# Two attentions of a transformer layer issued as one run of steps, with the dense products around them placed beside the steps

**Profile.** How to read it: one execution, slowest core, us unless ns; L and a number is a source line. 1 busy time by engine, 2 the same in 40 slices (tenths; PEclk the granted TensorE clock), 3 DMA queues, 4 the chain that set the end, 5 groups by cost and what they waited for, 6 DMA issues and landing times.

```text
span 3231.8 us, 44838 instructions
## 1 busy us (share of the span) xinstructions
PE 3073.6 (95%) x14188; PEld 2426.3 (75%) x14188; DVE 1299.0 (40%) x2259; ACT 729.8 (23%) x1486; POOL 2184.9 (68%) x3028
## 2 busy tenths in 40 slices
PE   5999999999989999999997879999999999999998
PEld 4667888888767688888885657778887776778886
DVE  4554343222465533534245454432224554442223
ACT  4422111010343111211023343310002333320101
POOL 5456778787864577888783326677878444777875
PEclk8999999999999999999998899999999999999999
DMA  4112223222321122222221102222222112222222
GB/s 155 65 67 79 98 98 105 97 98 98 122 80 66 66 98 96 97 98 98 98 101 51 56 33 82 85 92 98 98 98 98 55 58 69 95 79 98 96 98 87
DMA packets 77772, 282.88 MB, mean 88 GB/s; under 512 B 8624, under 2 KB 9136, under 8 KB 76848
## 3 DMA queue, kind: packets, MB, share of 16 engines
q1 hardware_dynamic: 74160, 267.31, 24.0%
q10 hardware_dynamic: 3456, 13.50, 1.2%
HBM read 278.68 MB, written 2.10 MB: 87 GB/s over the span
## 4 chain that ended last, share of the span: by engine, by line
PE 87%; DVE 7%; ACT 2%; issue 2%; DMA 0%; DVEq 0%; ACTq 0%; SPq 0%
PE pa L595 43%; PE pd L595 37%; PE pd L762 2%; PE po L787 1%; PE pa L624 1%; ACT work L186 1%; DVE pair L190 1%; PE pa L770 1%; DVE work L194 1%; DVE work L210 1%; DVE qk L190 1%; DVE t L190 1%; PE pd L806 1%; PE pd L658 1%; DVE work L190 0%
## 5 line engine op out<-in xcount | busy, mean ns | idle before, releaser
L551 POOL TENSOR_TENSOR w_lo<-w_raw,w_hi 128x256 fp32r<-128x256 f32 x2016 | 1561.6, 805 | 42.0
L546 POOL TENSOR_SCALAR w_hi<-w_raw 128x512 fp32r<-128x512 f32 x1008 | 625.1, 639 | 976.8 <-PE pa L595 597.6
L595 PE MATMUL pa<-h_hi,w_hi 128*128 128x512 f32 x1888 | 760.6, 403 | 21.8 <-issue 20.5
L595 PE MATMUL pa<-h_lo,w_hi 128*128 128x512 f32 x1888 | 743.8, 394 | 0.0
L595 PE MATMUL pa<-h_hi,w_lo 128*128 128x512 f32 x1888 | 743.6, 394 | 0.0
L595 PEld LDWEIGHTS pa<-h_hi,w_hi 128*128 128x128 f32 x1888 | 360.2, 191 | 124.6 <-issue 48.1
L595 PEld LDWEIGHTS pa<-h_lo,w_hi 128*128 128x128 f32 x1888 | 360.0, 191 | 77.6 <-issue 4.9
L595 PEld LDWEIGHTS pa<-h_hi,w_lo 128*128 128x128 f32 x1888 | 359.2, 190 | 77.2
L595 PE MATMUL pd<-b_hi,w_hi 128*128 128x512 f32 x1024 | 400.7, 391 | 5.7 <-DVE po L190 2.5
L595 PE MATMUL pd<-b_hi,w_lo 128*128 128x512 f32 x1024 | 398.7, 389 | 0.0
L595 PE MATMUL pd<-b_lo,w_hi 128*128 128x512 f32 x1024 | 398.7, 389 | 0.0
(11 more groups left out here) (169 smaller groups left out, 3235.2 us busy)
## 6 DMA issues: line engine op xcount, KB each, us to landing
w_raw<-in_w SPq DMA_DIRECT2D x504, 512.0 KB, 3.2
mrg<-in_mem ACTq DMA_DIRECT2D x4, 1024.0 KB, 4.9
mrg<-in_nabias ACTq DMA_DIRECT2D x2, 2048.0 KB, 8.3
x_res<-in_x SPq DMA_DIRECT2D x8, 256.0 KB, 5.4
out_y<-mrg ACTq DMA_DIRECT2D x8, 256.0 KB, 2.1
vbuf<-in_count ACTq DMA_DIRECT2D x2, 512.0 KB, 4.1
b_all<-in_delta ACTq DMA_DIRECT2D x2, 448.0 KB, 4.1
rope<-in_rope SPq DMA_DIRECT2D x1, 512.0 KB, 10.4
```

The source lines that it names most:

```text
L546: ins = nc.gpsimd.tensor_scalar(w_hi[:, j, half], raw[:, j % RR, half], 1.0, 1.0, ALU.mult, ALU.mult)
L551: ins = nc.gpsimd.tensor_tensor(w_lo[:, j, part], raw[:, j % RR, part], w_hi[:, j, part].bitcast(F32), ALU.subtract)
L595: ins = mm(out, a, b, start=(first and k == 0 and e == 0), stop=(last and k == k_n - 1 and e == 2))
```

**Starting point.**

| | us |
|---|---|
| median of 3 runs | 3235.96 |
| lowest and highest | 3231.57 and 3242.11 |
| the profiled execution | 3233.59 |
| its span in the trace | 3231.8 |
| TensorE busy (PE) | 3073.6, 95% of the span |
| GpSimd busy (POOL) | 2184.9, 68% |
| VectorE busy (DVE) | 1299.0, 40% |
| ScalarE busy (ACT) | 729.8, 23% |
| TensorE on the chain that ended last | 87% of the span |

**Task.**

```python
def even_mixer(h, positions, w_in, sinks, q_norm, w_uq, kv_norm, w_ukv, w_out):
    z = h @ w_in                                        # 512 x 1024 by 1024 x 1440
    qa, ka, va, cq, ckv, kr = jnp.split(z, EVEN_SPLITS, axis=-1)
    qa, ka = rope(qa ..., positions), rope(ka ..., positions)       # 8 heads and 2 heads of 64
    oa, _ = banded_attention(qa, ka, va, SWA_WINDOW - 1, sink=sinks)
    qb = (rms_norm_2(cq, q_norm) @ w_uq)                # from rank 384: 8 heads of 64 + 32
    q_nope, q_rope = jnp.split(qb, [MLA_NOPE_DIM], axis=-1)
    kvb = (rms_norm_2(ckv, kv_norm) @ w_ukv)            # from rank 256: 8 heads of 64 + 64
    k_nope, vb = jnp.split(kvb, [MLA_NOPE_DIM], axis=-1)
    k_rope = rope(kr[:, :, None, :], positions)[:, :, 0]            # shared by the heads
    ob = causal_mla_attention(q_nope, rope(q_rope), k_nope, k_rope, vb)
    o = jnp.concatenate([oa.reshape(b, s, -1), ob.reshape(b, s, -1)], axis=-1)
    return o @ w_out                                    # 512 x 1024 by 1024 x 1024

def second_block(x, mem, positions, ...):
    for layer in range(DEPTH):                          # layer 0: even_mixer, layer 1: dilated
        x = x + mixers[layer](rms_norm_2(x, mix_norms[layer]))
        x = x + memory_cross_attention(rms_norm_2(x, xn), rms_norm_2(mem, mn), wq, wkv, wo)
        x = x + swiglu(rms_norm_2(x, fn), wg, wu, wd)
    return rms_norm_2(x, final_norm)
```

**Change tried.** Both attentions become one run of 34 steps (32 of two tiles, and two that drain), made by `second`, whose list says which pieces stand beside each step. The projections of the banded pairs, the five latent chunks, the rotary key (Kr, Rr), the latent norms (Q, V, NQ, NV), the values (U) and the projections of the latent pairs (Cm, Rq, Rq2) are such pieces. The output projection is cut in two by the depth: the half that takes the banded heads becomes eight pieces A of 12 matmuls each, beside steps of the latent attention, each added to the residual by VectorE; the other half follows the run as a projection of half the depth. The order of the weight chunks follows (`SECOND`), four of them are loaded as two half rows, and the three unused chunks are no longer loaded. In each step of these two attentions whose pieces hold none of Cq, Cm, L, Kr, U or A, TensorE issues ten more products of 128x512 into the bank of the transposes, which overwrite them. The keys, values and mask of the banded attention and the roots of the latent norms lie in other buffers than before. The diff, cut to its core; ScalarE and VectorE have the matching pieces:

```diff
+SECOND = [0, 1, 2, 3, 6, 7, 8, 4, 9, 10, 5, 11, 12, 13, 14, (20, 0), 15, (22, 0), 16, (24, 0), (26, 0),
+          (20, 1), (22, 1), (24, 1), (26, 1)]
+NLOADED = NCHUNK - 2 * (24 + 5 * KT - len(FRONT)) - 3
...
-    tiles = [(ph, p, a) for ph in (mem, na) for p in range(ph.pairs) for a in range(len(ph.tiles))]
+    return one_run((mem, na), beside)
+
+
+def second(swa, mla):
+
+
+
+    beside = [
+        [(swa, 1, "Cq")],
+        [(LAT, 0, "L"), (swa, 1, "Rq")],
+        [(LAT, 1, "L")],
+        [(LAT, 2, "L")],
+        [(swa, 2, "Cq")],
+        [(LAT, 3, "L"), (swa, 2, "Rq")],
+        [(LAT, 0, "Q"), (LAT, 4, "L")],
+        [(swa, 3, "Cq")],
+        [(LAT, 0, "Kr"), (swa, 3, "Rq")],
+        [(LAT, 0, "V"), (LAT, 0, "Rr")],
+        [(LAT, 0, "NQ")],
+        [(LAT, 0, "NV")],
+        [(LAT, 0, "U")],
+        [(mla, 0, "Cm")],
+        [(mla, 0, "Rq"), (mla, 0, "Rq2")],
+        [(mla, 1, "Cm")],
+        [(mla, 1, "Rq"), (mla, 1, "Rq2")],
+        [],
+        [(LAT, 0, "Lm"), (LAT, 0, "A")],
+        [(LAT, 1, "A")],
+        [(mla, 2, "Cm")],
+        [(mla, 2, "Rq"), (mla, 2, "Rq2"), (LAT, 2, "A")],
+        [(LAT, 3, "A")],
+        [],
+        [(mla, 3, "Cm")],
+        [(mla, 3, "Rq"), (mla, 3, "Rq2"), (LAT, 4, "A")],
+        [(LAT, 5, "A")],
+        [],
+        [(LAT, 6, "A")],
+        [(LAT, 0, "M")],
+        [(LAT, 7, "A")],
+        [], [], [],
+    ]
+    return one_run((swa, mla), beside)
...
+def one_run(phases, beside):
+
+    tiles = [(ph, p, a) for ph in phases for p in range(ph.pairs) for a in range(len(ph.tiles))]
...
+            def load_halves(at, row, half):
+                sp.wait_ge(wsplit, at - RR + 1)
+                part = dram["w"][row:row + 2, :, 512 * half:512 * half + 512].rearrange("a p n -> p a n")
+                sp.dma_start(raw[:, at % RR].rearrange("p (a n) -> p a n", a=2), part).then_inc(loaded[at % RR], 16)
...
+            def keep_busy(bank, times):
+
+
+                c = n.n.get("cdone", 0)
+                pe.wait_ge(wsplit, n.at("wsplit", c))
+                for _ in range(times):
+                    mm(bank[:, :], w_hi[:, c % RW, 0:P], w_hi[:, c % RW, 0:S], start=True, stop=True)
...
+                elif what in ("Q", "V"):
+                    square_sum(3 if what == "Q" else 2, ones)
+                elif what in ("NQ", "NV"):
+                    for _ in range(3 if what == "NQ" else 2):
+                        n.take("t_full")
+                        n.take("split_full")
+                    n.latents = n.last("split_full")
...
+                elif what == "A":
+                    if p % 2 == 0:
+                        n.half_slot = next_chunk()
+                    if p == 0:
+                        pe.wait_ge(*n.banded)
+                    ins = linear(bank_a(), B, 4, 0, slot=n.half_slot, w_0=4 * (p % 2))
+                    ins.then_inc(*((cdone, 1) if p % 2 else (half_full, 1)))
...
+                elif what in ("Cg", "L"):
                     linear(bank_a()).then_inc(cdone, 1)
...
-                base, two = {}, []
+                base, two, dense = {}, [], False
                 for what, ph, p, a in steps:
                     if what == "piece":
                         piece(ph, p, a)
+                        dense = dense or a in ("Cq", "Cm", "L", "Kr", "U", "A")
...
-                                pe.wait_ge(kcopy, n.last("kcopy"))
+                                pe.wait_ge(kcopy, 2 * p + 2)
+                                pe.wait_ge(kr_full, 1)
...
@@ -765,6 +874,10 @@
                         g = n.take("tile_t")
                         bank = bank_a()
                         base[ph.kind, p, a] = n.n["pa_done"] - 1
+                        if a % 2 == 0 and ph.kind in ("swa", "mla"):
+                            if not dense:
+                                keep_busy(bank, 10)
+                            dense = False
                         pe.wait_ge(n_full, n.at("n_full", g))
                         for k in range(kn):
                             ins = nc.tensor.transpose(bank[:, k * P:k * P + P], pr[:, g % 5, k * P:k * P + P], ident)
...
+                            if ph.kind == "swa":
+                                n.banded = n.po_release[p % 2]
...
-            attend(Phase("swa", 4, 0), after=LATENTS.prepare(0))
-            linear(bank_a()).then_inc(cdone, 1)
-            note_qs()
-            rot(swap96)
-            square_sum(3, ones)
-            square_sum(2, ones)
-            for m in range(5):
-                n.take("split_full")
-                n.take("t_full")
-            wait_splits()
-            s = next_chunk()
...
-            pe.wait_ge(kr_full, 1)
-            attend(Phase("mla", 4, 4), after=MEMORY.prepare(0))
-            pad(3)
-            residual(B, prepare=True)
...
+            swa, mla = Phase("swa", 4, 0), Phase("mla", 4, 4)
+            piece(swa, 0, "Cq")
+            piece(swa, 0, "Rq")
+            run(second(swa, mla))
+
+            def half_residual():
+
                 split = n.last("split_full")
                 pe.wait_ge(split_full, split - 1)
                 for c in range(4):
@@ -1010,6 +1096,13 @@
                         else:
                             ins.then_inc(cdone, 1)
                         prepared()
+            half_residual()
+
+            def cross_and_ffn(last=False):
+                stream_norm()
+                memory(Phase("cross", 4, 4))
+                attend(Phase("cross", 4, 4))
+                half_residual()
                 ffn(last)
...
+                elif what == "L":
+                    n.latents[p] = not_here()
+                elif what == "Lm":
+                    load_mem("mem2")
...
+                elif what in ("Q", "V"):
+                    first, k_n = (0, 3) if what == "Q" else (3, 2)
+                    for m in range(first, first + k_n):
+                        wait_read(act, n, n.latents[m])
+                        square(crope[:, m])
+                    root(latent_root[what == "V"], k_n * P, S, k_n)
...
+                elif what == "A":
+                    n.take("pa_done")
+                    if p % 2:
+                        n.take("cdone")
...
+                elif what in ("Q", "V"):
+                    note_a()
+                elif what in ("NQ", "NV"):
+                    wait_root()
+                    tiles, r = (range(3), latent_root[0]) if what == "NQ" else (range(3, 5), latent_root[1])
+                    for k in tiles:
+                        gain = col("b0_qn", k) if k < 3 else col("b0_kvn", k - 3)
+                        lo_t(k, to_t(lambda o: scaled(o, crope[:, k], gain, r)), (h_lo, h_hi))
+                elif what == "U":
+                    n.take("cdone")
+                    note_a(4)
+                elif what == "A":
+                    i = n.take("pa_done")
+                    if p % 2:
+                        n.take("cdone")
+                        dve.wait_ge(cdone, n.last("cdone"))
+                    else:
+                        dve.wait_ge(half_full, p // 2 + 1)
+                    v.tensor_tensor(x[:, p], x[:, p], pa[i % RA][:, :], ALU.add).release(pa_done, i)
...
+            def half_residual(name):
+                clear_sum()
+                for m in range(8):
+                    add_x(m, m % 2 == 1)
+                    prepare(m, name)
+            half_residual("b0_x")
```

More of the change, by code:

```diff
@@ L266, in values @@
         elif self.kind == "swa":
-            a = kt * P + HD * j
+            return vbuf[:, kt * P + HD * j:kt * P + HD * j + HD]
         elif self.kind == "na":
@@ L282, in pieces @@
     def pieces(self):
[L284 to L292, removed]
+        return {"dil": ("Cq", "Ck", "Rq", "Cv", "Rk", "Tv"), "cross": ()}[self.kind]
+RET, LAT = Phase("ret", 2, 0), Phase("latents", 1, 0)
 def memory_steps(tiles):
@@ L430, in build @@
         acc = qs[:, 1]
-        rn = work[:, 3]
+        band, band_keys, band_values = mrg[:, 5, 0:2 * P], mrg[:, 6], mrg[:, 7]
+        latent_root = (vbuf[:, 0:S], vbuf[:, S:2 * S])
         mean, correction = pair2[:, 0], pair2[:, 1]
@@ L481, in build @@
         kr_full = sem("kr_full")
+        half_full = sem("half_full")
         ang_full, trig_full = sem("ang_full"), sem("trig_full")
@@ L513, in load @@
                 sp.dma_start(raw[:, at % RR], dram["w"][row]).then_inc(loaded[at % RR], 16)
+            def load_halves(at, row, half):
+                sp.wait_ge(wsplit, at - RR + 1)
+                part = dram["w"][row:row + 2, :, 512 * half:512 * half + 512].rearrange("a p n -> p a n")
+                sp.dma_start(raw[:, at % RR].rearrange("p (a n) -> p a n", a=2), part).then_inc(loaded[at % RR], 16)
             def straight(first, last, ahead):
+                if first % RR:
+                    load(first, first + ahead)
+                    first += 1
+                if last % RR:
+                    straight(first, last - 1, ahead)
+                    return load(last - 1, last - 1 + ahead)
```

(143 more changed lines are left out.)

18 lines of the change are left out of this document (6 added, 12 removed).

**Outcome.** Run time stayed within half a per cent, down by 0.15%.

| | before | after |
|---|---|---|
| median, us | 3235.93 (20 runs) | 3230.93 (20 runs) |
| lowest and highest | 3231.57 and 3242.11 | 3224.00 and 3236.77 |
| ratio, 95% interval | | 0.9985 (0.9979 to 0.9991) |
| the profiled execution and its span | 3233.59 and 3231.8 | 3224.00 and 3222.0 |
| TensorE busy | 3073.6, 95% | 3078.6, 96% |

The kernel became 5.0 us faster, 0.15%, where 47.6 us were forecast. The two spans differ by more than the medians, since the profiled execution after was the fastest of its 20; 5.3 us of that difference arose ahead of the stage (1713.35 us against 1718.65 us at its start), where no work was changed; in the kernels of the experiments, the same up to there, the stage starts between 1714.50 and 1721.75 us. So the stage is compared by its length.

What follows compares the result with a forecast made beforehand. TensorE's stream was taken to carry the program, with softmax setting the pace of steps lacking a full chunk. Stage terms 99.5, 6, 110 and 21.9 us sum to 237.4 us, 47.6 us less; predicted 3188 us, range 3169 to 3212 us.

Steps and rivals of the forecast that it cites:

- The start from which it reckoned: The stage from second banded projection to end of output projection takes 285.0 us before; a full-chunk step takes 7.11 us.
- A step with a full chunk of 24 products beside it: In the run of 34 steps, 14 such steps at 7.11 us each: 99.5 us.
- the sum: The stage after the change: 99.5, 6, 110 and 21.9 us make 237.4 us, 47.6 us less than before.
- a step without a full chunk at 5.5 us: The other 20 of 34 steps, with half a chunk or none, take 5.5 us each, 110 us in all.
- the part between the attentions as a pure gain: Between the two attentions TensorE is busy 12.75 us of 20; the gap was named as a source of the gain.
- a share of 6 us for rotations and square sums: Beside the 14 full-chunk steps, rotations and square sums were estimated to add 6 us.
- The half of the output projection beside the latent steps: Beside the latent attention steps, 21.9 us of output projection vanish into softmax waits.
- the half that is left: Behind the run of steps, the rest of the output projection is 96 products, 21.9 us.
- The spare products were to fill waits mostly: In the run of steps, 11 times 10 spare products, each ten 2.2 us, should mostly fill waits.
- The rival for the other side: Queued adds, copies and norms stretch all 34 steps to 7.9 us: stage 290.5 us, kernel 3241 us; no separate chance given.

**Why the prediction was wrong.**

**The start from which it reckoned held.** A step with a full chunk of 24 products beside it was to take 7.11 us, as before, and takes 7.12 us. The stage, from the second banded projection to the end of the output projection, was to fall from 285.0 us to 237.4 us and fell to 281.8 us, so the sum was 44.4 us short; the kernel went from 3235.93 to 3230.93 us, where 3188 us was forecast.

**The step that failed: a step without a full chunk at 5.5 us, norms included, and the part between the attentions as a pure gain.** The sum gave the norms of the latents nothing but a share of 6 us for rotations and square sums. In the trace of the kernel after, the steps that hold the norms or wait for them, 6 and 9 to 12, take 18.8 and 41.3 us where the sum had 7.1 and 23.6 us: 29.4 us of the missing 44.4, of which that share could have covered 6. This is the main cause. The sums of squares wait up to 5.5 us for squares that stand behind a softmax on ScalarE, and the chunk behind the sums starts only when they end, at 1771.78 us; the value products wait for five tiles that go to and fro between VectorE and ScalarE at 2.18 us each, with softmaxes between. With the norms left out, the kernel after took 3208.89 us instead of 3230.93 us, and the stretch around them, from the fourth latent chunk to the first latent projection, 55.5 us instead of 83.3 us, 27.8 us less; in the kernel before, the same work alone between the attentions cost 18.3 us of its stretch, and 22.3 us of the kernel. So the change did not hide them. With the same norm work put behind chunks, and the tiles overlapped, the stretch fell by 9.7 us and the kernel took 3224.52 us: that much of the cost was the place in the queue and the strict turns of the two engines over each tile; which of the two brought how much was not run apart. About 4.8 us of the 27.8 are the five sums of squares themselves, two matmuls each, which TensorE has to do in any order. The Trainium skill ("TensorE: Matmul & The Clock Gate", Architectural detail) calls ScalarE's and VectorE's queues strict FIFO; the chain agrees, with the square behind the exponentials at 1764.93 and 1765.83 us.

**The sum left no room for waits at all.** Length less busy time at the granted clock, worked out from the windows, puts TensorE's full-rate work in the stage at about 214 us before and 210 us after without the spare products. With 24.4 us of spare products that makes 234 to 238 us, and the forecast was 237.4 us: a stage in which TensorE is never held and never slowed. It had lost 71.1 us before. After the change it lost 47.0 us, and even with the norms left out, by the same estimate, 25 us.

**The half projection hid less than it was given.** The half of the output projection beside the latent steps was to vanish into softmax waits and bring 21.9 us. In four latent steps TensorE had been busy 18.44 of 21.83 us, at full clock, so 3.4 us were free for two half chunks of 2.7 us. Run with no spare products and the whole projection behind the steps, the kernel took 3235.28 us; with half of it beside the steps, 3230.31 us. It brings 5.0 us by the medians, whose difference is hardly clear of the noise, and 7.1 us by the traces: 9.8 us of the 21.9 still lengthen the steps, and the half that is left takes 26.5 us and not 21.9. There a tile has 12 products behind it instead of 24, and for six tiles the chain runs through the adds and splits of VectorE and ScalarE, as the kernel after shows:

```profile
1974.90 0.70 DVE x_res L195
1975.68 0.73 ACT h_hi L191
1976.44 1.34 DVE h_lo L203
1978.23 0.71 DVE po L195
1979.06 0.70 DVE x_res L195
```

From the first `x_res` in the chain, 1971.68 us, to the sixth, 1989.28 us, it is 3.52 us a tile, against 2.7 us for its 12 products.

**The spare products were to fill waits mostly; they do, and bring nothing.** Without them the kernel took 3230.31 us, with them 3230.93 us, the same within the noise. Behind the fourth latent chunk, where they all stand, they cost 4.7 us of their 24.4. In the last 16 steps they cost 3.6 us of their 11.1, and hold the clock at 0.98 instead of 0.92.

**The rest.** Steps 13 to 17 took 36.0 us for 30.7, and the last 16 steps 98.0 us for 91.2: in the latent steps TensorE now has more work than 5.5 us a step allow, for in four of them, with one chunk, two half chunks and ten spare products, it is busy 25.31 of 25.40 us at full clock. The first six steps took 45.9 us for 42.7.

**The rival for the other side** was that all 34 steps stretch to 7.9 us and the kernel takes 3241 us. The steps took 255.3 / 34 = 7.51 us on average, nearer to that than to the 6.34 us of the forecast, but mostly by the steps of the norms: 6 and 9 to 12 took 60.1 us, the other 29 steps 6.73 us on average. What was not settled is whether the run of steps makes the norms dearer, as the traces say (27.8 against 18.3 us), or leaves them as dear as before, as the whole times allow (22.0 and 22.3 us by the medians).

**What to carry to other kernels.**

Before work that stood alone is moved beside attention steps, price it where it will stand: list, for each piece, what TensorE will find ahead of it on VectorE and ScalarE, and put a chunk ahead of each product that must wait for them; here that order, with the tiles overlapped, was worth 6.4 us by the medians, where the whole change had brought 5.0 us. Count TensorE's free time in the steps that are to take more work: 3.4 us in four steps could not hide 5.3 us of half chunks. Check a forecast against TensorE's work at full rate: if the sum equals it, the sum has assumed that no wait is left. When two traces are compared, look first at a part that is the same in both kernels: here such a part differed by 2 us. A projection cut in half also halves the products behind which its per-tile adds and splits can hide.

**What the runs showed of the hardware.**

The spare products were expected to cost something or to win something. 24.4 us of them made the stage 2.9 us longer, and the part of it that holds them 4.7 us. Of the other 19.7 us, 10.0 us are idle time that TensorE had without them, and 9.7 us are what its other products took longer without them, at a lower clock. In the last 16 steps the granted clock was 0.92 without them and 0.98 with them, and TensorE's busy time 87.4 us and 93.3 us, only 5.9 us apart for 11.1 us of products.

The clock also differed where the work was the same: in the first part of the stage, up to the fourth latent chunk, it was 0.96 in two traces and 0.91 in four, and that part took 38.4 to 38.6 us or 40.5 to 40.7 us.
